# Expert rows scattered by GpSimd into two token-ordered lists

## What was changed

A block's gate (the routing weight) is now multiplied into the hidden rows, in VectorE's product of silu and up. For that the preamble places the gates as it places the token numbers: a further product on VectorE per group of assignments, 34 more small matmuls, and one more to spread them. GpSimd copies a block's column of gates ahead of each block. The result of a block is written by GpSimd with an indirect transfer, to row BLOCK + token of one of two lists in y (one for the first choice, one for the second); rows that are not used go to a spare place. ScalarE's stores, its scaling, and all but one of the zero writes go. SyncE loads both rows of each token directly in the last stage, with ten pairs of buffers instead of six, and all 17 tiles of x1 are loaded during the expert loop; the preamble's large tables share the memory of x1.

```diff
 # merge, SyncE
-                eng.dma_start(t["h2"][ds(at_tile(i, n), 128), :], h2[:, p, :]).then_inc(ev(f"h2_out{p}"), 16)
+                eng.dma_start(t["h2"][ds(at_tile(i, n) + BLOCK, 128), :], h2[:, p, :]).then_inc(ev(f"h2_out{p}"), 16)
                 if i is None and n == 0:
                     eng.wait_ge(ev("zeros_made"), 1)
-                for part in range(3):
-                    eng.dma_start(t["y_rows"][ds(at_tile(i, n) * 3 + 128 * part, 128), :], zeros[:, :]).then_inc(ev("zeros_out"), 16)
+                    eng.dma_start(t["h2"][0:BLOCK, :], zeros[0:BLOCK, :]).then_inc(ev("zeros_out"), 16)
...
 # experts, SyncE, last stage
+                eng.wait_ge(ev("all_stored"), 1)
+                def load_y(n):
+                    for j in range(TOP_K):
+                        r0 = (BLOCK + T) * j + BLOCK + 128 * n
+                        eng.dma_start(pick[n % N_PICK][j], t["y"][r0:r0 + 128, :]).then_inc(ev(f"picked{n % N_PICK}"), 16)
+                for n in range(N_PICK):
+                    load_y(n)
                 for n in range(NT):
+                    if n + N_PICK < NT:
+                        eng.wait_ge(ev("sum_ready"), n + 1)
+                        load_y(n + N_PICK)
                     eng.wait_ge(ev("final_ready"), n + 1)
...
 # experts, VectorE, preamble
+                    step(eng.tensor_tensor(gate_place[:, a, :], gate_place[:, a, :],
+                                           gates[:, :, :].rearrange("p a b -> p (a b)")[:, a].unsqueeze(2).to_broadcast([128, n_a, BLOCK]), ALU.mult))
+                    eng.sem_inc(ev("gates_placed"), 1)
...
-                step(eng.tensor_scalar(rows[:, 0:MAX_BLOCKS + 1], PG[:, 0, 0:MAX_BLOCKS + 1], 4.0, quarter[:, :], ALU.mult, ALU.add))
+                step(eng.tensor_scalar(row_of[:, 0, :], PG[:, 0, 0:MAX_BLOCKS + 1], quarter[:, :], unused[:, :], ALU.add, ALU.max))
+                step(eng.tensor_scalar(row_of[:, 1, :], row_of[:, 0, :], 4.0 * (BLOCK + T), -4.0 * (BLOCK + T), ALU.is_ge, ALU.mult))
+                step(eng.tensor_tensor(rows[:, 0:MAX_BLOCKS + 1, 0], row_of[:, 0, :], row_of[:, 1, :], ALU.add))
+                step(eng.tensor_copy(rows[:, 3:MAX_BLOCKS + 4, 1], row_of[:, 0, :]))
                 eng.sem_inc(ev("rows_ready"), 1)
+                eng.wait_ge(ev("gates_made"), 1)
+                step(eng.tensor_copy(of_gates[:, :], PH[:, 1, 0:MAX_BLOCKS + 1]))
+                eng.sem_inc(ev("gates_kept"), 1)
+                eng.wait_ge(ev("gates_spread"), 1)
+                step(eng.tensor_copy(gate_rows[:, :], PG[:, 1, 0:MAX_BLOCKS + 1]))
+                eng.sem_inc(ev("gate_rows_ready"), 1)
 # VectorE, block loop
-                    eng.wait_ge(ev(f"y{p}_out"), stored * 64 + 64)
+                    eng.wait_ge(ev(f"y{p}_out"), stored * 16 + 16)
...
-                        eng.tensor_tensor(hid[:, :], sg[:, :], PG[:, 0, 128:256], ALU.mult).then_inc(ev("hid_ready"), 1)
+                        eng.wait_ge(ev("gate_row_ready"), g + 1)
+                        eng.scalar_tensor_tensor(hid[:, :], sg[:, :], gate_row[:, p:p + 1], PG[:, 0, 128:256], ALU.mult, ALU.mult).then_inc(ev("hid_ready"), 1)
 # VectorE, last stage
-                    eng.wait_ge(ev("scaled"), n + 1)
-                    eng.scalar_tensor_tensor(a, b, gates[:, n, 1:2], a, ALU.mult, ALU.add).then_inc(ev("rows_summed"), 1)
+                    eng.wait_ge(ev(f"picked{n % N_PICK}"), 32 * (n // N_PICK + 1))
+                    eng.tensor_tensor(a, a, b, ALU.add).then_inc(ev("rows_summed"), 1)
 # ScalarE
-                        store_y(g, 1 - p)
...
-                    eng.activation(a, a, ACT.Copy, scale=gates[:, n, 0:1]).then_inc(ev("scaled"), 1)
 # GpSimd
+                def scatter(p, to):
+                    eng.sem_inc(ev("scatter_begun"), 1)
+                    eng.indirect_dma_start(t["y"].rearrange("t (q c) -> (t q) c", q=4), bass.IndirectOffsetOnAxis(ap=to, axis=0), y[p][:, :], None).then_inc(ev(f"y{p}_out"), 16)
...
+                scatter(0, spare_row[:, 0:1])
+                eng.wait_ge(ev("y0_out"), 16)
+                scatter(1, spare_row[:, 0:1])
+                eng.wait_ge(ev("y1_out"), 16)
+                eng.wait_ge(ev("gate_rows_ready"), 1)
                 with eng.Fori(0, n_pairs) as i:
                     for p in range(2):
                         eng.wait_ge(ev(f"gathered{p}"), i * 16 + 16)
-                        eng.tensor_copy(row[:, p:p + 1], rows[:, ds(i * 2 + (p + 2), 1)]).then_inc(ev("row_ready"), 1)
+                        eng.wait_ge(ev(f"y{1 - p}_out"), i * 16 + 16)
+                        eng.tensor_copy(row[:, p, :], rows[:, ds(i * 2 + (p + 2), 1), :].rearrange("p a b -> p (a b)")).then_inc(ev("row_ready"), 1)
+                        eng.wait_ge(ev("hid_ready"), i * 2 + (p + 1))
+                        eng.tensor_copy(gate_row[:, p:p + 1], gate_rows[:, ds(i * 2 + p, 1)]).then_inc(ev("gate_row_ready"), 1)
                         eng.wait_ge(ev("row_ready"), i * 2 + (p + 3))
                         eng.wait_ge(ev("xT_made"), i * 2 + (p + 1))
                         gather(p)
+                        eng.wait_ge(ev("y_kept"), i * 2 + (p + 2))
+                        scatter(1 - p, row[:, p, 1:2])
...
-                    for j in range(TOP_K):
-                        eng.indirect_dma_start(pick[n % N_PICK][j], None, t["y_rows"][:, :], bass.IndirectOffsetOnAxis(ap=dest[:, n, j:j + 1], axis=0)).then_inc(ev(f"picked{n % N_PICK}"), 16)
...
 # TensorE, preamble
+                def gates_of(g):
+                    eng.wait_ge(ev("gates_placed"), g + 1)
+                    for n in range(*PLACE_GROUPS[g]):
+                        q = n % 4
+                        ins = eng.matmul(PH[32 * q:32 * q + 32, 1, 0:MAX_BLOCKS + 1], gate_place[:, n, :], is_block[:, n, :], start=(n < 4), stop=(n >= NA - 4))
...
 # scratch
-    "h2": ((T, D), F32),
-    "y_rows": ((3 * 128 * NT, D), F32),
+    "h2": ((BLOCK + T, D), F32),
+    "y": ((TOP_K * (BLOCK + T), D), F32),
```

More of the change, by code:

```diff
@@ L1 @@
+import math
 from contextlib import ExitStack
@@ L2031 @@
 N_IOTA = 256
-N_KEPT = 12
 PACK = 128
@@ L2160, in _ @@
             eng.wait_ge(ev("tables_in"), 80)
-            eng.wait_ge(ev("zeros_out"), 16 * 3 * NT)
+            eng.wait_ge(ev("zeros_out"), 16)
             for p in range(2):
@@ L2393, in experts, with part @@
         of_quarters = sb("of_quarters", [128, MAX_BLOCKS + 1])
-        onehot = sb("onehot", [128, NT, TOP_K, N_EXPERTS])
-        member = sb("member", [128, NT, N_EXPERTS])
+        tiles = sb("tiles", [128, 3 + NT, D])
+        used = 0
+        def part(*shape):
+            nonlocal used
+            size = math.prod(shape)
+            flat = tiles[:, :, :].rearrange("p a n -> p (a n)")[:, used:used + size]
+            used += size
+            return flat
+        onehot = part(NT, TOP_K, N_EXPERTS).rearrange("p (a b e) -> p a b e", a=NT, b=TOP_K)
+        member = part(NT, N_EXPERTS).rearrange("p (a e) -> p a e", a=NT)
         CUT = 512 // NT
-        carry = sb("carry", [128, N_EXPERTS, NT])
+        carry = part(N_EXPERTS, NT).rearrange("p (e a) -> p e a", a=NT)
         blocks_i = sb("blocks_i", [128, N_EXPERTS], I32)
@@ L2407, in experts @@
         dest = sb("dest", [128, NT, TOP_K], I32)
+        row_of = sb("row_of", [128, 2, MAX_BLOCKS + 1])
+        of_gates = sb("of_gates", [128, MAX_BLOCKS + 1])
+        gate_rows = sb("gate_rows", [128, MAX_BLOCKS + 1])
+        gate_row = sb("gate_row", [128, 2])
+        spare_row = sb("spare_row", [128, 1], I32)
         block_i = sb("block_i", [128, NA], I32)
@@ L2410, in experts @@
         place = sb("place", [128, NA])
[L2411 to L2414, removed]
+        is_place = part(NA, BLOCK).rearrange("p (a b) -> p a b", b=BLOCK)
+        gate_place = part(NA, BLOCK).rearrange("p (a b) -> p a b", b=BLOCK)
+        is_block = part(NA, MAX_BLOCKS + 1).rearrange("p (a b) -> p a b", b=MAX_BLOCKS + 1)
+        rows = sb("rows", [128, MAX_BLOCKS + 4, 2], I32)
+        row = sb("row", [128, 2, 2], I32)
         share = sb("share", [128, 4])
-        x1 = sb("x1", [128, N_KEPT, D])
+        x1, maps = tiles[:, 3:3 + NT, :], tiles[:, 0:3, :]
         quarter = sb("quarter", [128, 1])
+        unused = sb("unused", [128, 1])
         restart = sb("restart", [128, N_EXPERTS, NT])
@@ L2431, in experts @@
         ident = const[:, 0, :]
-        N_PICK = 6
-        maps = is_block[:, :, :].rearrange("p a b -> p (a b)")[:, 0:3 * D].rearrange("p (a n) -> p a n", a=3)
         spare = [wgu[p][:, a, 2 * k:2 * k + 2, :].rearrange("p k n -> p (k n)") for p in range(2) for a in range(2) for k in range(KD // 2)]
+        spare += [wd[p][:, k, :] for p in range(2) for k in range(KE)]
+        N_PICK = 10
         pick = [spare[2 * n:2 * n + 2] for n in range(N_PICK)]
         out, squares = spare[2 * N_PICK:2 * N_PICK + 3], spare[2 * N_PICK + 3]
-        xs = [x1[:, n, :] if n < N_KEPT else wd[(n - N_KEPT) // 4][:, (n - N_KEPT) % 4, :] for n in range(NT)]
```

(76 more changed lines are left out.)

## The computation

```python
g_logits = x @ router_g_w + router_g_b            # 4 groups, top-1
e_logits = x @ router_e_w[grp] + router_e_b[grp]  # 8 experts in the group, top-2
gates = p_grp * softmax(top_v)                    # (T, 2)
# each expert's tokens, padded to whole blocks of rows
def run_block(tok, gate, e):
    xb = x_pad[tok]
    hdn = silu(xb @ wg[e]) * (xb @ wu[e])         # D_EXPERT = 512
    return (hdn @ wd[e]) * gate[:, None]
y = zeros.at[buf_tok].add(yb)                     # two rows are added per token
x = x + g2 * y
return rmsnorm(x, final_norm_w)
```

## The kernel as it stood

| quantity | before |
|---|---|
| time, median of 3 runs | 2940.0 us (2937.04 to 2946.08) |
| profiled execution, own time | 2939.38 us |
| its span, mean granted clock | 2937.6 us, 0.972 |
| PE / DVE / ACT / POOL busy | 92% / 52% / 29% / 12% |
| expert blocks, first gather to last down projection | about 2020 to 2848 us |
| last stage | about 2849 us to the end |
| DMA in 2100 to 2800 us | mean 298 GB/s |

### Its profile

The page is one execution under the profiler, slowest core; times in us unless marked ns, Lnnn a source line. Parts: engine busy times, 40 slices in busy tenths (PEclk is TensorE's granted clock), DMA queues, the critical chain, the costliest instruction groups (busy, mean ns, idle before and its releaser), DMA issues. The chain is left out here.

```text
span 2937.6 us, 80216 instructions
## 1 busy us (share of the span) xinstructions
PE 2701.2 (92%) x33393; PEld 1697.0 (58%) x33394; DVE 1522.7 (52%) x3711; ACT 842.3 (29%) x1739; POOL 352.0 (12%) x477
## 2 busy tenths in 40 slices
PE   6998999999999979899998699976999999999978
PEld 2443445454454558778877455535666666666653
DVE  3554466665566647677777344454333333333328
ACT  2654334444344424444444222210000000000006
POOL 0000000000000001112113000001222222122223
PEclk8999999999999989999999799987999999999999
DMA  8433123223242396556652685572798578778758
GB/s 311 157 129 134 55 101 129 101 92 108 83 159 103 118 239 166 163 146 171 183 157 87 196 311 205 208 272 103 274 367 319 226 273 325 276 293 314 301 206 345
DMA packets 307724, 580.30 MB, mean 198 GB/s; under 512 B 56494, under 2 KB 240742, under 8 KB 292168
## 3 DMA queue, kind: packets, MB, share of 16 engines
q1 hardware_dynamic: 257544, 486.12, 46.8%
q0 software_dynamic: 18736, 70.27, 6.9%
q10 hardware_dynamic: 31248, 21.08, 2.4%
HBM read 411.77 MB, written 165.60 MB: 197 GB/s over the span
## 5 line engine op out<-in xcount | busy, mean ns | idle before, releaser
L555 PE MATMUL pj_P<-normed,pj_wc 128*128 128x448 f32 (+2 forms) x1600 | 593.6, 518 | 1.0 <-ACT pj_stage L279 1.0
L2751 PE MATMUL moe_PG<-wgu,moe_xT 128*32 128x256 f32 x9600 | 552.2, 381 | 41.3 <-DVE moe_hid L2605 24.3
L2751 PEld LDWEIGHTS moe_PG<-wgu,moe_xT 128*32 128x32 f32 x9600 | 372.2, 110 | 202.3 <-issue 64.5
L555 PEld LDWEIGHTS pj_P<-normed,pj_wc 128*128 128x128 f32 x1600 | 295.3, 190 | 259.0 <-issue 241.5
L2762 PE MATMUL moe_PTY<-wd,moe_hT 128*32 128x256 f32 x4800 | 291.1, 379 | 5.4 <-DVE moe_hT L2608 5.4
L2650 ACT ACTIVATE moe_sg<-moe_PG 128x128 f32<-128x128 f32 x150 | 41.7, 278 | 828.7 <-PE moe_PG L2751 652.5
L2591 DVE STREAM_TRANSPOSE moe_xT<-moe_xg 128x256 f32<-128x256 f32 x151 | 98.5, 653 | 320.5 <-PE moe_PG L2751 314.0
L2184 PE MATMUL merge_PO<-merge_w,merge_mT 128*128 128x512 f32 x544 | 238.7, 597 | 0.2 <-DMA merge_w<-in_w_out 0.2
L2762 PEld LDWEIGHTS moe_PTY<-wd,moe_hT 128*32 128x32 f32 x4800 | 187.3, 110 | 79.4 <-DVE moe_hT L2608 9.3
L2690 POOL DMA_INDIRECT moe_xg<-scratch_h,moe_row x152 | 148.6, 977 | 566.9 <-DVE moe_xT L2591 558.6
L2184 PEld LDWEIGHTS merge_PO<-merge_w,merge_mT 128*128 128x128 f32 x544 | 102.3, 191 | 123.7 <-issue 123.1
(11 more groups left out here) (431 smaller groups left out, 4009.2 us busy)
## 6 DMA issues: line engine op xcount, KB each, us to landing
wgu<-in_w_gate SPq DMA_DIRECT2D x32, 2048.0 KB
wgu<-in_w_up SPq DMA_DIRECT2D x32, 2048.0 KB
wd<-in_w_down SPq DMA_DIRECT2D x32, 2048.0 KB
scratch_y_rows<-merge_zeros SPq DMA_DIRECT2D x51, 512.0 KB, 4.7
scratch_hk<-pj_hk SPq DMA_DIRECT2D x16, 1344.0 KB, 5.1
normed<-scratch_hk SPq DMA_DIRECT2D x32, 640.0 KB, 8.0
re_hkf<-scratch_hk SPq DMA_DIRECT2D x32, 640.0 KB
scratch_y_rows<-moe_y ACTq DMA_DIRECT2D x604, 32.0 KB
```

Source lines behind the costliest of these rows:

```text
L555: ins = eng.matmul(bank[:, 0:wp], wc[:, j, k, :], hT[:, k, k0:k0 + wp], start=(k == 0), stop=(k == KD - 1), skip_group_check=True)
L2751: ins = eng.matmul(PG[32 * q:32 * q + 32, 0, 0:256].rearrange("p (a b) -> p a b", a=2), xT[:, k, :], wgu[p][:, :, k, 128 * q:128 * q + 128 ...
```

## On the chip

Slower: a run takes 1.5% more time than it did.

| quantity | before | after |
|---|---|---|
| time, median | 2940.76 us (4 runs) | 2985.74 us (4 runs, 2984.14 to 2990.07) |
| ratio after / before | | 1.0152, 95% interval 1.0135 to 1.0169 |
| span of the profiled execution | 2937.6 us | 2982.3 us |
| first transpose of x to last copy of y (the block loop) | 836.5 us | 882.3 us |
| last copy of y to first sum of rows | 16.5 us | 8.7 us |

The change costs 45 us, and the block loop alone is 45.8 us longer. The other parts nearly cancel: the preamble is 3.5 us longer, the last stage 2.8 us shorter, and the expert stage began 1.8 us earlier.

The account below looks back on a forecast made before the run. The prediction took TensorE as the expert loop's limit, with GpSimd's gather hidden until the change delays it. Its sum was 2940 + 60 (loop) + 4 (preamble) - 7 (last stage, zero rows) = 2997, shaded to 2990 us, range 2918 to 3065.

Parts of the forecast that it names:

- The main cause: Expert loop: scatter ahead of the next gather ends the gather's issue near 6.2 us behind gate/up instead of 2.4.
- The landing: Expert loop: a gather lands 6.3 us behind its issue while weights load, with only 5.0 us left for it.
- the rival of the prediction: Expert loop: scatter and gather land in under 5 us, TensorE's pace holds, 2930 us remain; chance of faster 0.28.
- The loop's size: Expert loop: 85 blocks under weight loads at 6.2 us in place of 5.5 add about 60 us.
- The new wait for a scatter's landing: GpSimd in the expert loop: waiting for the last scatter but one can make a block 6.6 us instead of 6.2.
- The preamble: Before the expert loop: VectorE's extra steps, the spare scatters and the gate rows add about 4 us.
- The last stage: After the loop: direct loads and no ScalarE scaling leave about 10 of 16 us before the first sum, about 6 back.
- The zero rows: Merge stage: the zero writes lie under TensorE's merge, so dropping them gives about 1 us.
- The total: Whole kernel: the terms sum to 2997 us, shaded to a likeliest 2990; chance of slower 0.64.

## Afterwards

### Why the prediction was right, and where its sizes were off

- **The main cause.** The prediction held that GpSimd's program, which runs in order, would put the next block's gather behind the copy of y and the scatter, so that it would miss its date while weights load. That is what happened: VectorE's waits for the gather rose from one of 2.5 us to 247 us (55 waits) in the middle of the loop, and the block loop from 836.5 to 882.3 us; the whole kernel took 45 us more. It is shown from both sides. The changed kernel with the gather issued ahead of the scatter, and the same transfers, took 2941.7 us, equal to before (ratio 0.9988 to 1.0019). The kernel before, with its direct stores and its gather merely held as long (issued 5.8 us behind the transpose instead of 2.4; 5.9 in the changed kernel), took 2993.4 us.
- **The landing.** It was taken as 6.3 us under load, unchanged. In the changed kernel the blocks that waited for their gather got it 6.4 us (median) behind the end of its issue. Sharing GpSimd's queue with a scatter lengthened it by some tenths of a us at most, and the rival of the prediction, that it would fall under 5 us without the four stores per block, did not come true. With no weights loading, at the start of the loop, it took 1.8 us (issue's end at 2012.59, transpose at 2014.43). By the Trainium skill, "DMA: Bandwidth & Descriptors", in its anatomy of GpSimd's transfers, such a DMA takes about 2.0 us and a share that grows with its bytes, an estimate of 2.3 us for 128 KB; the idle landing is near it, the loaded one far above.
- **The loop's size, predicted 60 us, measured 46.** Two terms were mis-sized and one was missing. Of late blocks, whose transpose has to wait for their gather, 85 were reckoned, from a loaded time of 500 us, and VectorE waited for a gather in 64. Each was to come 6.2 us behind the block before it, 0.7 more than the average of 5.5. By the starts of the transposes that held where two late blocks followed one another (6.2 us, 20 times), but a late block behind a punctual one came some 6.9 us behind it, so that the mean is 6.7 and the 64 cost about 73 us. The missing term is a gain. The others came every 5.2 us, not at the average of 5.5, which gave back about 26 us. The prediction took TensorE's pace in the loop as nearly all matmul time; but in the kernel before, VectorE waited in 64 blocks for a direct store to land before its copy of y (136.9 us of waits from 2080 to 2830 us), and ScalarE's sigmoid then came behind four store issues. These blocks took 5.9 us each, the others 5.3. With the scatter in the stores' place the waits are gone, and the punctual blocks run at 5.2. This is read from the traces; no run changed the stores alone.
- **The new wait for a scatter's landing** was named as a further 0.4 us per block at worst. Moved out of the gather's way, it gave 2981.2 us against 2985.7: a share of a few us, not told apart from none by the times, and 7 us of the loop by the traces.
- **The preamble** was put at 4 us and took 3.5. TensorE's gate matmuls (2008.7 to 2011.9 us) lay beside VectorE's steps for the row numbers and the issue of the first gather, and the two spare scatters ended as the first gated product became due (0.2 us of wait).
- **The last stage** was to give back 6 us and gave 2.8. Its first step did better than said: the time from the last copy of y to the first sum fell by 7.8 us. The step that failed is the one behind it, that VectorE's passes would then set the pace: the first output store, issued behind 22 loads on SyncE's queue, held its buffer until 15 us later, and VectorE stood 7.1 us for it. Before, the loads went by GpSimd's queue and did not stand ahead of the stores. By the Trainium skill, "DMA: Bandwidth & Descriptors", on queues, rings and completion order, each DMA engine consumes a ring's descriptors in ring order; the trace fits that, with some 6.2 of the loads' 11.5 MB moved when the store was issued. That a shallower prefetch would win this back was not tried.
- **The zero rows** (about 26.6 MB less written in the merge stage) brought next to nothing, as predicted: in the kernel before, TensorE was busy for 251.8 of the 260 us from 1700 to 1960, and the expert stage began 1.8 us earlier, which is less than executions differ by (in the kernel with the held gather, whose code is the same up to there, the first transpose of x came 4.5 us later than in the kernel before).
- **The total** came to 2985.7 us against 2990. The sum behind it was 2997, 11 us too high: the loop's loss was put 14 us too high and the last stage's gain 3 us too high. The sum had been shaded down by 7 with no term for it, and in the loop the costlier late blocks, the smaller number of them and the missing gain partly cancelled. That the total comes so near is in part luck.

### What to carry to other kernels

An engine that issues transfers in order is a schedule: before giving it a second job, write down when the first job's issue ends and when its landing is due, under the load of the busiest stretch, and put the request that has the earlier date first. Here the same two transfers cost 44 us more in one order than in the other. A gain can also lie in a wait that the average hides: here the change also took away VectorE's waits for stores, and the late gather covered that gain. And count progress in work done, not in busy share: a kernel with TensorE busy 99% of the loop ran no faster than one with 95%.

### What the runs showed of the hardware that was not expected

With the gather first, TensorE hardly ever pauses, and its matmuls came more slowly. Gate/up passes in the timeline of the kernel before, at the pace that it reaches between waits:

```profile
2228.58 3.66 PE L2751 MATMUL moe_PG<-wgu,moe_xT 128*32 128x256 f32 x64
2232.03 1.94 PE L2762 MATMUL moe_PTY<-wd,moe_hT 128*32 128x256 f32 x32
2233.76 3.66 PE L2751 MATMUL moe_PG<-wgu,moe_xT 128*32 128x256 f32 x64
```

and with the gather first:

```profile
2248.29 2.07 PE L2811 MATMUL moe_PTY<-wd,moe_hT 128*32 128x256 f32 x29
2250.02 3.86 PE L2800 MATMUL moe_PG<-wgu,moe_xT 128*32 128x256 f32 x61
2253.52 0.38 PE L2811 MATMUL moe_PTY<-wd,moe_hT 128*32 128x256 f32 x1
2253.63 0.47 PE L2800 MATMUL moe_PG<-wgu,moe_xT 128*32 128x256 f32 x3
2253.74 2.09 PE L2811 MATMUL moe_PTY<-wd,moe_hT 128*32 128x256 f32 x31
2255.56 3.84 PE L2800 MATMUL moe_PG<-wgu,moe_xT 128*32 128x256 f32 x62
```

A block takes 5.18 us in the first and 5.54 in the second (2250.02 to 2255.56), with the same granted clock of 1.00 and the same mean of 379 to 382 ns per record. The program deals its 128x32 matmuls in turn to four groups of 32 rows of PSUM. In the first trace their records start nearly together (7 ns is the median spacing of successive starts in 2100 to 2800 us), and gate/up and down do not mix; in the second they are spread (median 34 ns), and the last of one pass overlap the first of the next. In 2100 to 2800 us TensorE's busy time is 29 us more than before for almost the same number of records. Its idle time ahead of gate/up, 41.3 us in the kernel before, is down to 10.8:

```profile
L2800 PE MATMUL moe_PG<-wgu,moe_xT 128*32 128x256 f32 x9600 | 601.8, 382 | 10.8 <-DVE moe_hid L2647 5.1
```

The gather is early in both kernels, so it is not what removed this idle time; what differs is the scatter in place of the direct stores, for which VectorE waits 134.6 us before its copy of y in 2100 to 2850 us of the one and a scatter's landing 1.4 us in the other. The gain seems to have been lost again to slower issue, and the block loop is as long as before (835.0 and 836.5 us). That is read from two traces, and no run isolates it. What sets the pattern, and whether the pauses of the kernel before restore it, stays open.
